# Queries and keys: the order of the last tiles, of two map loads and of two weight splits

## The chip, the cores and the metric

The kernel runs on all eight cores of one Trainium2 chip, each core on its own part of the tokens; the cores do not talk to each other. The time is device microseconds of the slowest core. A core has a matmul engine (TensorE, PE), a vector engine (VectorE, DVE), a scalar engine (ScalarE, ACT), GpSimd (POOL) and a queue engine (SyncE, SP) that issues most transfers. They run side by side and meet only at semaphores. All transfers of a core share 16 DMA engines.

## The reference

One pre-normalised layer with three attention branches that read one combined projection:

```python
h = rms_norm(x, norm_g[l])
p = jnp.einsum('btd,dc->btc', h, w_in[l])
(qa, ka, va, za, qb, kb, vb, zb, qc, kc, vc, zc, ga, gb, gc) = jnp.split(p, SPLIT_POINTS, axis=-1)
qa = rms_norm(qa.reshape(B, T, H_A, 2, HEAD_DIM), qk_gain_a[l, 0])   # and ka, qb, kb, qc, kc alike
oa = diff_attention(qa, ka, va, ...)          # 4 heads with 2 maps each, over all keys
ob = neighbourhood_attention(qb, kb, vb, ...) # 8 heads, near keys
oc = sliding_window_attention(qc, kc, vc, ...)# 8 heads on 2 key heads, near keys
m = sigmoid(ga) * (oa*silu(za) @ w_proj_a) + sigmoid(gb) * (...) + sigmoid(gc) * (...)
x = x + m @ w_out
```

The sequences have 2048 and 512 tokens of 1024 channels, all in float32.

## The kernel before, in words

Every fp32 product is made of three: each operand is split into a high part (rounded by an ACT copy) and a low part (the rest, by a POOL subtraction), and PE multiplies high by high, high by low and low by high. A product of one 128-column weight tile with the 1024 channels is 8 x 3 = 24 matmuls into one PSUM bank.

The stages follow one another: values; **queries and keys** (`stage_queries_keys`, about 128 to 394 us in the profile); attention A (`stage_attend_a`, from 394 us); neighbourhood attention; sliding window; merge. Between stages all engines meet at a barrier, so a stage ends with its slowest engine.

**Queries and keys.** The list `QK_TILES` gives the order of 25 weight tiles: per head of A one key tile and two query tiles, then four key tiles of B with a query tile after each, the key tile of C, and four z (gate) tiles. A tile is worked in blocks of tokens: key tiles of A in five blocks, of B and C in three (256, 384, 256 and 128, 384, 128 tokens wide), queries and z in one of 352. These are blocks 0 to 50; the last four are z and are only copied out, `count` is 47. For one of the other blocks m: PE makes the products and, two blocks later, two matmuls that sum the squares (L709, L710); ACT squares twice (L636, L639), takes the root (L648) and makes the high part (L656); DVE makes the low part of the square (L685), a reciprocal (L691) and a multiplication (L693); POOL makes the low part (L612); SP stores both parts to HBM (L576, L578).

Weights of tile n (tiles 0 to 24) go through `qk_weights`: SP loads them (L518) into one of two raw buffers, once tile n - 2 has been split by POOL; ACT makes the high part (L522) into one of three buffers, once PE has finished tile n - 3, and POOL the low part (L526). ACT and POOL do their part for tile n + 2 at the first block of tile n; on ACT the squares of that block stand ahead of it. SP's place for the load of tile n is ahead of the store of block `first[n-4] - 2`. All of SP's work, the stores too, is one list in program order.

At the end of the stage something is fetched for the next. The keys' tokens `turns` are no longer read once all key and value products are made, and are carved into a ring of split weights for "jobs" (products of the gates, z and later ones: `job_helpers`) and three buffers for the maps of attention A (`map_helpers`: two transfers of 512 KB of keys, L732, and four of 88 KB of queries, L736). Before the change, SP waits at block 44 for **all** blocks' products and for the A keys to be stored and loads map 0; at block 46 it waits for the last z weights to be split and loads the weights of job 0 (L1032) into the raw buffer `keep_x` that they leave; map 1 is loaded behind the last store. ACT and POOL split job 0 (L1042, L1049) there.

**Attention A.** A unit is 128 queries of one map pair. PE makes scores (L958, L959), between them quarter pieces of a job's 24 matmuls (L1060); DVE adds the distances (L852) and combines the two maps (L870); ACT takes exponents (L896), and in the same list makes the high part of the weights of later jobs and takes finished gates (L915); POOL scales a map (L833) and makes low parts of weights (L1049). PE does job 0 in step 0, job 1 in step 1, job 2 in step 2. Scores alternate between two PSUM buffers, so score n waits until DVE has read score n - 2. The low parts of jobs 1 and 2 were made on POOL at units 0 and 1 (`begun`); SP loads the weights of jobs 1, 2 and 3 ahead of the distances and values.

## Time and profile before

| | |
|---|---|
| Three runs | 842.34, 848.88 and 933.24 us, median 848.88 us |
| The profiled execution | 842.39 us; span of its slowest core (core 3) 840.6 us, the others 828.6 to 837.0 us |
| PE busy | 782.6 us, 93% of the span |
| DVE, ACT, POOL busy | 57%, 48%, 36% |
| Bytes moved | 121.28 MB per core, mean 144 GB/s |

PE is busy at nearly all times. In the picture of the span in 40 slices of 21 us the slice from 378 to 399 us has the only 6 of PE's row between the start and the end, and the next has also a TensorE clock below full in its part; that is where queries and keys give over to attention A.

### The profile page before, as it was taken

Reading aid. Unit: us, or ns where it says so; the run is one execution under the profiler, and the core shown is the slowest. Engines: PE = TensorE matmul, PEld = TensorE weight load, DVE = VectorE, ACT = ScalarE, POOL = GpSimd, SP = SyncE. Lnnn points to the kernel's source line nnn. Section 1 sums busy time; section 2 is a strip of 40 time slices with the busy share of each in tenths; the row PEclk is TensorE's granted clock in tenths of the full one; section 3 lists DMA queues with packets and bytes.
Section 4 is the critical chain, followed back from the end, with each engine's and each line's share of the span. In section 5 each row is a group of like instructions: output and inputs, shape, how many; then the busy total and the mean of one; then the engine's idle time right before and its main releaser. Section 6 shows DMA issues by size and latency. Waiting matters only on the chain. (4 is left out here: it accounts for less than half of the span.)

```text
span 840.6 us, 13172 instructions; the slowest of 8 cores (828.6 to 840.6 us)
## 1 busy us (share of the span) xinstructions
PE 782.6 (93%) x4906; PEld 737.6 (88%) x4906; DVE 480.9 (57%) x896; ACT 406.4 (48%) x795; POOL 302.8 (36%) x170
## 2 busy tenths in 40 slices
PE   5999999999999999996699999888899999999985
PEld 3788789999999999996588988888789998899985
DVE  3556532118878779972777777124445664846721
ACT  4533431034454456543476666444565667773420
POOL 4100032024354356544554443140013332557751
PEclk8999999999999999998899999998999999999998
DMA  6353334123453545559994562099947222325543
GB/s 195 125 166 139 112 86 132 76 91 107 138 150 106 153 140 167 168 196 231 289 219 113 142 157 73 27 263 253 226 135 225 79 76 76 96 82 149 164 138 112
DMA packets 64945, 121.28 MB, mean 144 GB/s; under 512 B 7281, under 2 KB 40305, under 8 KB 63474
## 3 DMA queue, kind: packets, MB, share of 16 engines
q1 hardware_dynamic: 61570, 108.38, 45.9%
q10 hardware_dynamic: 3312, 12.06, 4.9%
q8 instruction: 40, 0.66, 0.3%
q14 instruction: 23, 0.19, 0.1%
HBM read 95.57 MB, written 24.84 MB: 143 GB/s over the span
## 5 line engine op out<-in xcount | busy, mean ns | idle before, releaser
L1049 POOL TENSOR_TENSOR keep_turns<-keep_x,keep_turns 128x1024 fp32r<-128x1024 f32 (+1 forms) x43 | 88.5, 2061 | 163.3 <-ACT keep_turns L1042 163.3
L691 DVE RECIPROCAL qk_qk<-qk_qk 128x416 f32<-128x416 f32 (+4 forms) x47 | 111.0, 2362 | 22.0 <-ACT qk_qk L648 22.0
L526 POOL TENSOR_TENSOR early_lo<-keep_x,early_hi 128x1024 fp32r<-128x1024 f32 x25 | 60.4, 2414 | 72.1 <-ACT early_hi L522 72.1
L612 POOL TENSOR_TENSOR qk_qk_lo<-qk_qk,qk_qk_hi 128x416 fp32r<-128x416 f32 (+4 forms) x47 | 45.3, 963 | 77.0 <-ACT qk_qk_hi L656 77.0
L719 PE MATMUL qk_acc<-keep_turns,early_hi 128*128 128x416 f32 (+2 forms) x208 | 67.4, 324 | 0.9 <-PEq L142 0.9
L720 PE MATMUL qk_acc<-early_kv_lo,early_hi 128*128 128x416 f32 (+2 forms) x208 | 67.3, 324 | 0.0
L721 PE MATMUL qk_acc<-keep_turns,early_lo 128*128 128x416 f32 (+2 forms) x208 | 67.3, 324 | 0.0
L719 PE MATMUL qk_acc<-keep_q_hi,early_hi 128*128 128x352 f32 (+1 forms) x200 | 65.6, 328 | 1.1 <-POOL early_lo L526 1.0
L720 PE MATMUL qk_acc<-keep_q_lo,early_hi 128*128 128x352 f32 (+1 forms) x200 | 65.5, 327 | 0.0
L721 PE MATMUL qk_acc<-keep_q_hi,early_lo 128*128 128x352 f32 (+1 forms) x200 | 65.4, 327 | 0.0
L833 POOL TENSOR_TENSOR aa_prob<-aa_prob,aa_stat 128x2048 f32<-128x2048 f32 (+1 forms) x12 | 43.2, 3600 | 61.0 <-DVE aa_stat L886 61.0
L438 PE MATMUL val_pair<-early_hi,keep_turns 128*128 128x512 f32 (+1 forms) x152 | 59.3, 390 | 2.9 <-POOL early_lo L321 1.5
L636 ACT ACTIVATE keep_z_early<-qk_acc 128x416 f32<-128x416 f32 (+4 forms) x47 | 21.9, 466 | 75.5 <-PE qk_acc L721 70.6
L1042 ACT ACTIVATE keep_turns<-keep_x 128x1024 fp32r<-128x1024 f32 (+1 forms) x43 | 38.6, 897 | 40.9 <-PE mrg_acc L1060 21.6
L321 POOL TENSOR_TENSOR early_lo<-val_w_raw,early_hi 128x640 fp32r<-128x640 f32 (+1 forms) x12 | 18.4, 1541 | 110.2 <-ACT early_hi L275 110.1
L439 PE MATMUL val_pair<-early_lo,keep_turns 128*128 128x512 f32 (+1 forms) x152 | 57.6, 379 | 0.0
L440 PE MATMUL val_pair<-early_hi,early_kv_lo 128*128 128x512 f32 (+1 forms) x152 | 57.5, 378 | 0.0
L1049 POOL TENSOR_TENSOR keep_turns<-keep_w_raw,keep_turns 128x1024 fp32r<-128x1024 f32 (+1 forms) x21 | 42.1, 2006 | 36.3 <-ACT keep_turns L1042 36.3
L982 PE MATMUL aa_o_ps<-aa_turned,aa_v 128*128 128x128 f32 (+1 forms) x384 | 50.5, 274 | 2.9 <-ACT keep_o_a L911 2.9
L958 PE MATMUL aa_score<-keep_turns 128*128 128x512 f32 (+1 forms) x96 | 42.3, 441 | 10.7 <-PEq L550 5.6
L982 PEld LDWEIGHTS aa_o_ps<-aa_turned,aa_v 128*128 128x128 f32 x384 | 48.6, 191 | 4.2 <-issue 2.6
L896 ACT ACTIVATE aa_prob<-aa_prob,aa_stat 128x2048 f32<-128x2048 f32 (+1 forms) x24 | 48.0, 2000 | 5.3 <-DVE aa_stat L859 5.3
(205 smaller groups left out, 2169.3 us busy)
## 6 DMA issues: line engine op xcount, KB each, us to landing
keep_x<-in_w_qk SPq DMA_DIRECT2D x25, 512.0 KB, 5.1
keep_turns<-k_a SPq DMA_DIRECT2D x16, 512.0 KB, 7.0
keep_turns<-q SPq DMA_DIRECT2D x92, 88.0 KB, 6.3
keep_x<-in_w_mrg ACTq DMA_DIRECT2D x15, 512.0 KB, 4.2
keep_x<-in_x SPq DMA_DIRECT2D x12, 512.0 KB, 3.7
keep_x<-in_w_mrg SPq DMA_DIRECT2D x12, 512.0 KB, 4.6
keep_near<-in_bias_b SPq DMA_DIRECT2D x15, 320.0 KB, 10.5
v_a<-val_v_out SPq DMA_DIRECT2D x16, 256.0 KB, 2.7
```

The source lines that it names most:

```text
L438: pe.matmul(out, hi[:, k, cols], w_hi[:, k, w], start=(k == 0), stop=False)
L439: pe.matmul(out, hi[:, k, cols], w_lo[:, k, w], start=False, stop=False)
L440: last = pe.matmul(out, lo[:, k, cols], w_hi[:, k, w], start=False, stop=(k == KD - 1))
L526: pool_e.tensor_tensor(w_lo[n % n_w], w_raw[n % 2], w_hi[n % n_w].bitcast(F32), ALU.subtract).then_inc(w_low, 1)
L612: pool_e.tensor_tensor(qk_lo[m % 2][:, 0:w], qk[m % 2][:, 0:w], qk_hi[m % 2][:, 0:w].bitcast(F32), ALU.subtract).then_inc(lo_ready, 1)
L691: dve.reciprocal(r[:, 0:w], r[:, 0:w]).then_inc(inv_ready, 1)
L719: pe.matmul(out, w_hi[s][:, k, :], hi[:, k, cols], start=(k == 0), stop=False)
L720: pe.matmul(out, w_hi[s][:, k, :], lo[:, k, cols], start=False, stop=False)
L721: last = pe.matmul(out, w_lo[s][:, k, :], hi[:, k, cols], start=False, stop=(k == KD - 1))
L896: act.activation(p[0:r, :], p[0:r, :], ACT.Exp, bias=st[0:r, 4 + c:5 + c], accum_out=st[0:r, 6 + c:7 + c]).then_inc(exp_done, 1)
L982: last = pe.matmul(o_ps[:, 0:r], v[u // OWN % 2][:, m, :], turned[u % 2][:, m, 0:r], start=(m == 0), stop=(m == KEYS_A - 1))
L1049: pool_e.tensor_tensor(w_lo[j % n][:, 0:ks, :], raw[j % n][:, 0:ks, :], w_hi[j % n][:, 0:ks, :].bitcast(F32), ALU.subtract).then_inc(w_low, 1)
```

## The change

- The order of the tiles: the B and C keys are moved up, so that all keys (blocks up to 44) are done ahead of the last two query tiles (blocks 45 and 46). `keys_end` is 45.
- SP no longer waits for all products but for those of the keys, one block earlier in its list (43), and loads map 0; map 1 is loaded two blocks later (45), ahead of the last two stores.
- The weights of two jobs, 1 and 0, are loaded at the end of the list, behind all stores, each once the raw buffer is free. ACT splits job 0 ahead of the take of z block 49 and job 1 ahead of that of block 50; POOL makes both low parts within the stage.
- Attention A then loads jobs 2 and 3 only, and no longer splits job 1 in its step 0.

The number of products, splits and bytes is the same.

```diff
-            + [tile for n in range(4) for tile in (("k_b", n), ("q", 8 + n))] + [("k_c", 0)]
+            + [("k_b", 0), ("q", 8), ("k_b", 1), ("q", 9), ("k_b", 2), ("k_b", 3), ("k_c", 0), ("q", 10), ("q", 11)]
...
+    keys_end = first[[kind for kind, _ in QK_TILES].index("k_c") + 1]
...
-                if m == count - 3:
+                if m == keys_end - 2:
-                    sp.wait_ge(acc_ready, count)
+                    sp.wait_ge(acc_ready, keys_end)
                     for s in range(2):
                         sp.wait_ge(stored[s], 32 * len(range(s, n_stored_a, 2)))
                     ahead["maps"](sp, 0)
-                if m == count - 1:
-                    sp.wait_ge(w_low, len(QK_TILES))
-                    ahead["load"](sp)
+                if m == keys_end:
+                    ahead["maps"](sp, 1)
                 store(m)
-            ahead["maps"](sp, 1)
+            for n in (1, 0):
+                sp.wait_ge(w_low, len(QK_TILES) - n)
+                ahead["load"](sp, n)
...
-            pool_e.wait_ge(acc_ready, count)
-            ahead["low"](pool_e)
+            pool_e.wait_ge(acc_ready, keys_end)
+            for n in range(2):
+                ahead["low"](pool_e, n)
...
-                if m == len(blocks) - 1:
-                    ahead["high"](act)
+                if count + 2 <= m < count + 4:
+                    ahead["high"](act, m - count - 2)
...
-    begun = [[1], [2]] + [[] for n in range(steps - 1)]
+    begun = [[], [2]] + [[] for n in range(steps - 1)]
...
-                        load_w(sp, 2 * c + 1)
-                        if c == 0:
-                            load_w(sp, 2)
+                        load_w(sp, 2 + c)
...
-                    high_w(act, 1)
                     high_w(act, 2)
```

SP at the end of queries and keys, before: `keep_x<-in_w_qk` is a load of a tile's weights (here that of z tile 24, the last), `keep_turns` a map, `keep_x<-in_w_mrg` the weights of a job, the rest are stores.

```order
L518 DMA keep_x<-in_w_qk 128x1024 [waits keep_qk_w_low]
L576 DMA k_b<-qk_qk_hi 128x256 [waits qk_hi_ready]
L578 DMA k_b<-qk_qk_lo 128x256 [waits qk_lo_ready]
L576 DMA q<-qk_qk_hi 128x352 [waits qk_hi_ready]
L578 DMA q<-qk_qk_lo 128x352 [waits qk_lo_ready]
L732 DMA keep_turns<-k_a 64x2048 [waits qk_stored1,qk_stored0,qk_acc_ready]
```

The same place of the change, from the load of the z weights before the last (tile 23) on:

```order
L518 DMA keep_x<-in_w_qk 128x1024 [waits keep_qk_w_low]
L735 DMA keep_turns<-k_a 64x2048 [waits qk_stored1,qk_stored0,qk_acc_ready]
L735 DMA keep_turns<-k_a 64x2048
L739 DMA keep_turns<-q 64x352 x4
L577 DMA k_c<-qk_qk_hi 128x384 [waits qk_hi_ready]
L579 DMA k_c<-qk_qk_lo 128x384 [waits qk_lo_ready]
L518 DMA keep_x<-in_w_qk 128x1024 [waits keep_qk_w_low]
L577 DMA k_c<-qk_qk_hi 128x128 [waits qk_hi_ready]
L579 DMA k_c<-qk_qk_lo 128x128 [waits qk_lo_ready]
L735 DMA keep_turns<-k_a 64x2048 x2
L739 DMA keep_turns<-q 64x352 x4
```

The loads of the z tiles 23 and 24 stood ahead of the maps with two stores between; now map 0 stands between them, and both stand behind stores of C's keys.

SP from map 1 to the barrier, before (the first two rows store block 46):

```order
L576 DMA k_c<-qk_qk_hi 128x128 [waits qk_hi_ready]
L578 DMA k_c<-qk_qk_lo 128x128 [waits qk_lo_ready]
L732 DMA keep_turns<-k_a 64x2048 x2
L736 DMA keep_turns<-q 64x352 x4
L550 UNCONDITIONAL_BRANCH [waits qk_stored1,qk_stored0]
```

and in the change, behind map 1:

```order
L577 DMA q<-qk_qk_hi 128x352 [waits qk_hi_ready]
L579 DMA q<-qk_qk_lo 128x352 [waits qk_lo_ready]
L577 DMA q<-qk_qk_hi 128x352 [waits qk_hi_ready]
L579 DMA q<-qk_qk_lo 128x352 [waits qk_lo_ready]
L1032 DMA keep_x<-in_w_mrg 128x1024 [waits keep_qk_w_low] x2
L551 UNCONDITIONAL_BRANCH [waits qk_stored1,qk_stored0]
```

The last thing that SP issues ahead of the barrier was map 1, which nobody in this stage reads; it is now the weights of two jobs, which ACT and POOL split within it. (`keep_x<-in_w_mrg` of job 0 stood ahead of the store of block 46.)

## Rows read from the trace of the kernel before

**Rows 1.** The page: span of the slowest core, which is core 3.

```profile
span 840.6 us, 13172 instructions; the slowest of 8 cores (828.6 to 840.6 us)
```

**Rows 2.** Who waited for whom, PE, whole span: total, times, longest.

```profile
PE aa_score L958 <- PEq L550: 5.6, 1, 5.6
PE aa_score L958 <- DVE aa_stat L852: 5.1, 2, 4.8
PE aa_acc L1060 <- POOL keep_turns L1049: 1.5, 1, 1.5
```

**Rows 3.** The page, costliest groups: xcount | busy us, mean ns | idle before, releaser.

```profile
L612 POOL TENSOR_TENSOR qk_qk_lo<-qk_qk,qk_qk_hi 128x416 fp32r<-128x416 f32 (+4 forms) x47 | 45.3, 963 | 77.0 <-ACT qk_qk_hi L656 77.0
```

**Rows 4.** The timeline, PE: start, us, line, operation, tiles [idle before, releaser].

```profile
356.81 0.33 PE L719 MATMUL qk_acc<-keep_q_hi,early_hi 128*128 128x352 f32 x1
...
360.65 0.34 PE L709 MATMUL qk_side<-early_hi,early_head_ones 128*128 128x384 f32 x1
...
371.26 0.38 PE L719 MATMUL qk_acc<-keep_q_hi,early_hi 128*128 128x352 f32 x1
...
380.71 0.43 PE L719 MATMUL qk_acc<-keep_q_hi,early_hi 128*128 128x352 f32 x1 [1.00 <-POOL early_lo L526]
...
394.35 0.77 PE L958 MATMUL aa_score<-keep_turns 128*128 128x512 f32 x1 [5.64 <-PEq L550]
...
418.24 0.74 PE L958 MATMUL aa_score<-keep_turns 128*96 128x512 f32 x1 [4.84 <-DVE aa_stat L852]
...
430.02 0.47 PE L958 MATMUL aa_score<-keep_turns 128*128 128x512 f32 x1 [0.24 <-DVE aa_stat L852]
```

**Rows 5.** The timeline, SP's queue, 366 to 394 us.

```profile
366.17 0.43 SPq L518 DMA_DIRECT2D keep_x<-in_w_qk  x1
...
389.81 1.07 SPq L732 DMA_DIRECT2D keep_turns<-k_a  x2
390.94 2.45 SPq L736 DMA_DIRECT2D keep_turns<-q  x4
```

**Rows 6.** DMA issues from 365.5, 367, 384.7 and 397 us on: KB, us to landing.

```profile
keep_x<-in_w_qk SPq DMA_DIRECT2D x1, 512.0 KB, 5.6
...
keep_x<-in_w_qk SPq DMA_DIRECT2D x1, 512.0 KB, 8.2
...
keep_x<-in_w_mrg SPq DMA_DIRECT2D x1, 512.0 KB, 5.7
...
keep_x<-in_w_mrg ACTq DMA_DIRECT2D x1, 512.0 KB, 12.3
```

**Rows 7.** All transfers of line 1032, the jobs' weights: time to landing.

```profile
DMA to landing us min/median/max: 2.6/3.6/12.3
```

**Rows 8.** The timeline, POOL's splits of weights ahead of the barrier.

```profile
362.69 2.39 POOL L526 TENSOR_TENSOR early_lo<-keep_x,early_hi 128x1024 fp32r<-128x1024 f32 x1 [2.08 <-ACT early_hi L522]
...
391.68 2.34 POOL L1049 TENSOR_TENSOR keep_turns<-keep_x,keep_turns 128x1024 fp32r<-128x1024 f32 x1 [2.26 <-ACT keep_turns L1042]
```

**Rows 9.** The timeline, DVE, POOL and ACT in attention A, 403 to 427 us.

```profile
403.01 0.16 DVE L886 RECIPROCAL aa_stat<-aa_stat 128x1 f32<-128x1 f32 x1 [0.48 <-ACT aa_prob L896]
...
406.34 3.61 POOL L833 TENSOR_TENSOR aa_prob<-aa_prob,aa_stat 128x2048 f32<-128x2048 f32 x1
...
407.11 1.06 ACT L1042 ACTIVATE keep_turns<-keep_x 128x1024 fp32r<-128x1024 f32 x1 [1.89 <-DMA keep_x<-in_w_mrg]
...
412.26 2.37 POOL L1049 TENSOR_TENSOR keep_turns<-keep_x,keep_turns 128x1024 fp32r<-128x1024 f32 x1
...
412.36 4.42 DVE L870 SCALAR_TENSOR_TENSOR aa_prob<-aa_prob,aa_stat 128x2048 f32<-128x2048 f32 x1
...
422.53 1.06 ACT L1042 ACTIVATE keep_turns<-keep_x 128x1024 fp32r<-128x1024 f32 x1 [8.64 <-DMA keep_x<-in_w_mrg]
...
426.12 2.35 DVE L870 SCALAR_TENSOR_TENSOR aa_prob<-aa_prob,aa_stat 128x2048 f32<-128x2048 f32 x1
```

**Rows 10.** Stretch: us, busy of PE, PEld, DVE, ACT, POOL (instructions), clock, DMA share, GB/s.

```profile
404.84:418.24 13.40, 7.03 (x38) 6.07 (x37) 10.50 (x16) 5.99 (x8) 9.79 (x4) 0.91 1.04 274
```

More of the change, by code:

```diff
@@ L1643, in build_program @@
             load_map = map_helpers(t, maps)[-1]
-            ahead = {"load": lambda sp: load_w(sp, 0), "high": lambda act: high_w(act, 0),
-                     "low": lambda pool_e: low_w(pool_e, 0), "maps": load_map}
+            ahead = {"load": load_w, "high": high_w, "low": low_w, "maps": load_map}
             stage_queries_keys(nc, t, const, h, scratch, z, z_early[:, 2 * TQ:], store_last, values_stored, fetch_ahead, ahead)
```

## The prediction

> **What bounds the kernel now.** The page's first line gives the span of core 3, 840.6 us [rows 1]; the profiled execution took 842.39 us, so 1.8 us lie around the span. PE is busy for 93% of it, so only PE's waits and its clock can move the end much. The view of waits, PE alone, comes next: three of its lines belong to the place that the change touches [rows 2]. PE stood 5.6 us at the barrier behind queries and keys, 1.5 us for the low part of job 1's weights, and 4.8 us for DVE. The timeline gives the places: PE starts attention A at 394.35 us, ends job 1 at 413.40 us (418.24 - 4.84) and goes on only at 418.24 us [rows 4]. At 430.02 us, in step 3, it waits 0.24 us; from there PE sets attention A's pace, so what is won or lost by then stays in the span.
>
> What held the barrier is read in the queues. SP issued map 1 until 393.4 us (390.94 + 2.45) [rows 5], and POOL's low part of job 0 ended at 394.02 us (391.68 + 2.34) [rows 8]; PE started 0.33 us after the later one. The change takes map 1 off this end, but puts the weights of a second job on it.
>
> **The chain to the new barrier.** PE's work up to the z tiles is only reordered, so z tile 21 could start at 371.3 us as before [rows 4]. Block 45 now ends one query tile, 3.84 us (360.65 - 356.81) [rows 4], and two pairs of sums, an estimated 0.5 us, ahead of that: at 366.9 us. From there:
>
> 1. *Split of z 21.* ACT squares block 45, then makes the high part, POOL the low part. Before, this took from a query tile's end at 360.65 to 365.08 us (362.69 + 2.39), 4.4 us [rows 4, 8]. So it is ready at 371.3 us, just in time: 0.
> 2. *Load of z 23.* SP issues it only behind the store of block 42, whose low part stands on POOL behind z 21's split and, 128 columns wide, takes less than the mean of 0.96 us [rows 3]; with an estimated 0.4 for it and 0.3 for the issue the load goes out at 372.0 us. Before, it went out at 366.17 us [rows 5]. It lands 5.6 us later, as that one did [rows 6]: 377.6 us. ACT's 1.06 [rows 9] and POOL's 2.4 us [rows 8] give 381.1 us. PE gets there at 379.6 us, waits 1.5 us (before 1.0 us, at 380.71 [rows 4]), and ends z 23 at 385.0 us.
> 3. *Load of z 24.* Map 0 stands between: 1.07 + 2.45 = 3.5 us of issue [rows 5]. Then comes the store of block 43; the load goes out at 376.8 us. Behind a map it lands after 5.7 us (job 0's before) to 8.2 us (z 24's before) [rows 6]; I take 6.3, nearer to the one that stood behind a map: 383.1 us, split at 386.6 us. PE waits 1.6 us and ends z 24 at 390.5 us; before it ended at 394.35 - 5.64 = 388.7 us [rows 4].
> 4. *The last store.* POOL makes block 45's low part behind z 24's split, until 387.5 us. Block 46's root, reciprocal and product come out at about the same time, and its high and low part add an estimated 0.5 and 1.0 us: 389.1 us. Only behind this store stand the loads of the jobs: 389.5 and 389.9 us. Before, job 0's stood ahead of the last store.
> 5. *Their split.* Landing 5.7 us, the row of the same line behind a map [rows 6]: 395.6 us. Floor: the line's median of 3.6 us [rows 7]; ceiling: the 8.2 us of z 24's load [rows 6]. High part 1.06, low part 2.34 twice, since both are POOL's [rows 8]: 401.3 us. With 0.33 us PE starts attention A at **401.6 us, 7.2 us later** than before, having stood 11 us instead of 5.6.
>
> Two query stores now stand behind map 1; they land while POOL still splits, so they cost 0 (up to 2 us if that cover went).
>
> For step 5 the Trainium skill (DMA: Bandwidth & Descriptors, Anatomy of one DMA) gives 2.0 us plus bytes over 436 GB/s for a transfer. By it the two loads, 1.05 MB together, would land after an estimated 4.4 us, and the sum would be 1.7 us less; the 5.6 and 8.2 us of 512 KB here [rows 6] do not follow it.
>
> **What attention A gives back.** I count from its start S (before: 394.35).
>
> - *Job 1's weights* are ready: PE's wait of 1.5 us goes [rows 2], and job 1 ends at S + 17.5 instead of S + 19.0.
> - *ACT* no longer makes job 1's high part in step 0, and its 1.9 us wait for job 3's load [rows 9] goes, since map 1 and job 1 are out of the queue: the exponent behind it comes 1.9 us sooner.
> - *DVE's combination* (L870) took 4.42 us from 412.36 us, while POOL's L1049 ran until 414.63 us; with POOL idle it took 2.35 us [rows 9]. It ended 2.15 us after POOL did: next to nothing of it went on beside POOL. POOL lost time at job 1's low part: the reciprocal that releases its scaling ended at 403.17 us, the scaling began at 406.34 us [rows 9]. Now POOL scales from S + 8.8 to S + 12.4 and makes the low parts of jobs 2 and 3 until S + 17.2. DVE is held until then and ends at S + 19.4, before at S + 22.4. PE's scores come 1.5 us after: S + 20.9, before S + 23.9. **3.0 us won**; PE still waits 3.4 us there.
> - *Clock.* Behind its waits of 5.64 and 4.84 us PE's first score matmul took 0.77 and 0.74 us, behind 0.24 us it took 0.47 us [rows 4]: it came back on the lower of its two levels. Over the 13.40 us that the longer part of the second wait fills, the granted clock was 0.91 [rows 10]. Whether a wait of 3.4 us does this too no row here tells. Bounds: nothing, or about 1.9 us (4 us at half rate) won. I take nothing, since 3.4 is nearer to 4.84 than to 0.24.
> - *Job 4's weights* held ACT for 8.64 us until 422.53 us [rows 9], after 12.3 us of transfer [rows 6]. Map 1 and job 1 are 1.9 MB less in the queue; at 274 GB/s [rows 10] that is 7 us. I take 6: they come at S + 22, no longer late for step 2's exponent. Step 3 then starts when PE is ready: S + 20.9 and 11.4 us, or 9.8 us at full clock (before 430.02 - 418.24 = 11.8), so S + 32.3; before S + 35.7. **3.4 us won** in all; 5.0 at best, 1.5 at worst (the wait for job 1 alone).
>
> On DVE and POOL the Trainium skill (SBUF — State Buffer, Who interferes with whom) says that a VectorE instruction with two SBUF inputs and a GpSimd one that reads SBUF shut each other out for the whole instruction. By that rule the combination ends at an estimated S + 19.5, and the trace agrees (2.15 us after POOL's end, 2.35 us alone). Were it only slowed to half, it would end at S + 18.4 and another 1 us would be won.
>
> **Sum.** 842.4 + 7.2 - 3.4 = **846.2 us**, against the profiled execution. The median of the three runs, 848.88 us, is 6.5 us above that execution and another run was 842.34; 846 lies between. About 2% (17 us) is what a measurement of this kernel can tell from no change, so this is a forecast of "within 2%", a little on the slow side.
>
> **The rivals.**
>
> - *The transfers are quick* (chance 0.2, not slower). If every load here lands in the median 3.6 us [rows 7], z 23 waits for nothing, z 24 0.4 us, block 46's low part is ready at 386.5, the jobs' weights land at 390.9 and POOL ends at 396.6 us: S is 397.0, 2.6 us later. With 3.4 to 5.0 us won that is 840.0 to 841.6 us, **840.8**. For it: 3.6 is a median of 64 transfers. Against it: those in this stretch took 5.6 to 8.2 us [rows 6]. It decides when the jobs' weights land before 392 us. It is never worth 2%.
> - *SP's list backs up* (0.2, slower). One mechanism: z 23, map 0, z 24, map 1 and the job weights stand in one list, each behind work that waits for the landing before it. With 8.2 us for each load z 23 is split at 383.7, z 24 at 388.6, the jobs' loads go out at 391.9 and S is 406.3, 12.0 us late; ACT and POOL then have jobs 2 to 4 late as before, and only 1.5 us come back: 842.4 + 12.0 - 1.5 = **852.9 us**. It decides from landings over 7 us on. For it: 8.2 and 12.3 us [rows 6].
> - *Half of the gain doesn't come* (0.1): PE's wait for job 1 goes, but DVE stays held by the same low parts on POOL, so 1.5 of 7.2 us come back: 848 us.
>
> The forecast itself has 0.5 and runs from 843 to 849 us (one end of the landings or of the gain at a time).
>
> **Range and chances.** To hold 8 in 10 the range takes in most of both rivals: 838 to 855 us. Faster by over 2% would need 831 us; no case comes there: 0.03 for what I have not seen. Slower by over 2% would need more than twice the second rival's price: 0.05. Within 2%: 0.92.
>
> **What would show it.** PE's wait at the barrier grows to about 11 us, ended by POOL's low part of job 1; z 23 and z 24 wait 1 to 2 us each for POOL; their loads go out at 372 and 377 us with map 0 between; the 1.5 us wait for L1049 is gone; that for L852 is 3 to 4 us; step 3 starts 32 us after the first score. I am wrong if PE waits less than 7 us at the barrier or starts attention A before 397 us (the first rival), or if a new wait appears later than 32 us into attention A.

## The result, and the profile after

The changed kernel took 850.75 us in the median of 14 runs (848.07 to 869.64), the kernel before 845.12 us in 14 runs beside it. In some executions of either kernel the cores of one half of the chip run at a lower clock and the time is some per cent longer; the medians count these, three of 14 before and one of 14 after, while the ratio is that of the others alone. It is **1.0086, 95% interval 1.0067 to 1.0104: 7.3 us slower**. That is far under the 2% named ahead, and yet the interval leaves out 1: the change is a small loss, not "no change". 846.2 us were forecast, 3.8 us above the profiled execution of the kernel before.

The profiled execution took 850.75 us. Rows of its page and of PE's waits first (the page's groups: xcount | busy us, mean ns | idle before, releaser; the waits of core 0: us in total, times, longest):

```profile
span 849.0 us, 13172 instructions; the slowest of 8 cores (835.2 to 849.0 us)
...
L722 PE MATMUL qk_acc<-keep_q_hi,early_hi 128*128 128x352 f32 (+1 forms) x200 | 66.6, 333 | 7.8 <-POOL early_lo L526 7.6
...
PE aa_score L958 <- PEq L551: 7.2, 1, 7.2
PE aa_score L958 <- DVE aa_stat L853: 4.4, 2, 3.6
```

Against [rows 2]: the wait for job 1's weights (1.5 us) is gone, DVE's went from 5.1 to 4.4, the barrier's from 5.6 to 7.2 (the profiled core is core 3 before and core 0 after). New is the wait of the z tiles for their split weights, 7.6 us in two pieces. The timeline of PE has them in their places (start, us, line, operation, tiles [idle before, releaser]), as [rows 4] has those of before:

```profile
381.90 0.43 PE L722 MATMUL qk_acc<-keep_q_hi,early_hi 128*128 128x352 f32 x1 [1.74 <-POOL early_lo L526]
...
391.88 0.66 PE L722 MATMUL qk_acc<-keep_q_hi,early_hi 128*128 128x352 f32 x1 [5.87 <-POOL early_lo L526]
392.34 0.49 PE L723 MATMUL qk_acc<-keep_q_lo,early_hi 128*128 128x352 f32 x1
...
395.73 0.32 PE L723 MATMUL qk_acc<-keep_q_lo,early_hi 128*128 128x352 f32 x1
...
404.87 0.77 PE L958 MATMUL aa_score<-keep_turns 128*128 128x512 f32 x1 [7.21 <-PEq L551]
...
425.74 0.47 PE L958 MATMUL aa_score<-keep_turns 128*96 128x512 f32 x1 [3.56 <-DVE aa_stat L853]
...
426.69 0.63 PE L959 MATMUL aa_score<-keep_turns 128*96 128x512 f32 x1
...
438.99 0.47 PE L958 MATMUL aa_score<-keep_turns 128*128 128x512 f32 x1 [0.86 <-DVE aa_stat L853]
```

z 23 waited 1.7 us, z 24 5.9 us. The first half of z 24 then ran at the lower clock (0.49 us a matmul for 0.32): z 24 took 5.8 us instead of 3.9. Attention A starts at 404.87 us and its fourth unit (step 3) 34.1 us later.

What kept z 24 is in SP's queue (start, us to issue):

```profile
372.27 0.43 SPq L518 DMA_DIRECT2D keep_x<-in_w_qk  x1
372.83 1.15 SPq L735 DMA_DIRECT2D keep_turns<-k_a  x2
374.02 2.62 SPq L739 DMA_DIRECT2D keep_turns<-q  x4
376.68 0.60 SPq L577 DMA_DIRECT2D k_c<-qk_qk_hi  x1
377.33 0.71 SPq L579 DMA_DIRECT2D k_c<-qk_qk_lo  x1
378.08 0.55 SPq L518 DMA_DIRECT2D keep_x<-in_w_qk  x1
...
390.26 0.33 SPq L577 DMA_DIRECT2D q<-qk_qk_hi  x1
...
394.42 0.32 SPq L579 DMA_DIRECT2D q<-qk_qk_lo  x1
394.78 1.12 SPq L1032 DMA_DIRECT2D keep_x<-in_w_mrg  x2
```

The two loads leave where the forecast put them (372.0 and 376.8). The landings of the first and the second, from the DMA issues at these two times:

```profile
keep_x<-in_w_qk SPq DMA_DIRECT2D x1, 512.0 KB, 6.0
...
keep_x<-in_w_qk SPq DMA_DIRECT2D x1, 512.0 KB, 10.2
```

And what ACT and POOL did with them, and with the jobs' weights behind:

```profile
388.35 1.06 ACT L522 ACTIVATE early_hi<-keep_x 128x1024 fp32r<-128x1024 f32 x1 [8.31 <-DMA keep_x<-in_w_qk]
...
392.89 0.50 ACT L659 ACTIVATE qk_qk_hi<-qk_qk 128x352 fp32r<-128x352 f32 x1 [2.30 <-DVE qk_qk L696]
...
401.79 1.06 ACT L1042 ACTIVATE keep_turns<-keep_x 128x1024 fp32r<-128x1024 f32 x1 [8.05 <-DMA keep_x<-in_w_mrg]
...
403.09 1.05 ACT L1042 ACTIVATE keep_turns<-keep_x 128x1024 fp32r<-128x1024 f32 x1
...
402.99 4.67 POOL L1049 TENSOR_TENSOR keep_turns<-keep_x,keep_turns 128x1024 fp32r<-128x1024 f32 x2 [8.59 <-ACT keep_turns L1042]
```

ACT stands 8.3 us in its own list for z 24's weights; behind them in that list are the roots and high parts of the last two query blocks. So their stores leave at 390 to 394 us, and behind these the jobs' loads at 394.8.

One more reading decides how this is to be counted. POOL's two low parts run from 402.99 to 407.66 us, but attention A starts at 404.87. The second one by itself:

```profile
405.29 2.36 POOL L1049 TENSOR_TENSOR keep_turns<-keep_x,keep_turns 128x1024 fp32r<-128x1024 f32 x1
```

On all eight cores A starts 1.88 us behind the start of the first low part, which is still running, and 0.42 us ahead of the second, which so runs in attention A and not within the stage: **the barrier does not wait for POOL's low parts to end** (the kernel opens its blocks with `no_gpsimd_drain=True`). What A does follow is ACT: it starts 0.73 us behind the end of ACT's second high part (404.14 us on core 0). What the barrier waited for in the kernel before is shown by SP's own waits at the barrier, first before, core 3, then after, core 0 (us in total, times, longest):

```profile
SPq L550 <- PEq L550: 0.2, 1, 0.2
```

```profile
SPq L551 <- PEq L551: 8.0, 1, 8.0
SPq L551 <- DMA q<-qk_qk_lo: 0.6, 1, 0.6
```

Before, SP waited for nobody, on all eight cores: its issues of map 1 end at 393.39 us [rows 5] and A starts 0.96 us later, and 0.96 or 0.97 us later on each of the eight, while the end of job 0's low part lies anywhere from 0.7 us ahead of A's start to 0.2 us behind it. SP's list set the barrier, not job 0's split. After, SP stands 6.7 to 8.2 us for the other engines, which wait for the job weights.

**All cores.** Single cores mislead here: in the kernel before, four cores start A at 390.3 to 391.6 us and four at 394.4 to 396.6, and the profiled core 3 is of the late ones. So I compare means of the eight cores of one profiled execution each. "z waits" are PE's waits at the z tiles, S the first score of attention A, step 3 the first score of its fourth unit, counted from S. The last columns are the ratio to the kernel before and its 95% interval, from timed runs.

| kernel | z waits | S | step 3 | S + step 3 | span | ratio | interval |
|---|---|---|---|---|---|---|---|
| before | 0.3 | 393.3 | 35.2 | 428.5 | 834.4 | 1 | |
| changed | 6.5 | 403.0 | 32.6 | 435.6 | 841.7 | 1.0086 | 1.0067 to 1.0104 |
| tile order alone | 3.9 | 397.0 | 34.6 | 431.6 | 837.2 | 1.0034 | 1.0014 to 1.0054 |
| two jobs alone | 0.4 | 395.3 | 33.0 | 428.3 | 833.4 | 0.9988 | 0.9964 to 1.0013 |
| order and two jobs | 3.3 | 400.5 | 32.8 | 433.3 | 839.5 | 1.0055 | 1.0031 to 1.0079 |
| changed, map 0 behind z 24's load | 3.9 | 402.9 | 33.0 | 435.9 | 842.0 | 1.0080 | 1.0053 to 1.0108 |
| changed, one job | 6.6 | 400.2 | 35.5 | 435.8 | 842.2 | 1.0092 | 1.0059 to 1.0125 |
| changed, job loads early | 5.8 | 401.2 | 32.1 | 433.3 | 838.1 | 1.0040 | 1.0015 to 1.0066 |
| changed, z 24 loaded by ACT | 4.9 | 401.9 | 32.2 | 434.1 | 843.5 | 1.0100 | 1.0075 to 1.0126 |

Forecast were S + 7.2 and 3.4 back, 3.8 us in all; measured are S + 9.7, 2.6 back, 7.1 in all, and the span 7.3 us longer. What lies behind step 3 is the same in both (405.9 and 406.1 us): **the whole loss is in hand by step 3**. Over the kernels of this table that remainder runs from 404.8 to 409.4 us, so single profiles are good to 1 or 2 us, and I use them for places and the ratios for verdicts. S itself differs between the cores of one execution by 3 to 8 us (396.6 to 404.7 us with order and two jobs), so 1 us between two means of S shows nothing by itself.

### The profile page after: what moved, and what is told of

Read it like the earlier page. It is cut to its first block and busy times, and to the rows that moved or that the text cites. A ratio compares the mean times of both kernels' runs of the same rounds, so it can differ in the third digit from the quotient of the medians.

```text
span 849.0 us, 13172 instructions; the slowest of 8 cores (835.2 to 849.0 us)
## 1 busy us (share of the span) xinstructions
PE 784.2 (92%) x4906; PEld 738.0 (87%) x4906; DVE 475.7 (56%) x896; ACT 405.1 (48%) x795; POOL 302.3 (36%) x170
## 5 line engine op out<-in xcount | busy, mean ns | idle before, releaser
L958 PE MATMUL aa_score<-keep_turns 128*128 128x512 f32 (+1 forms) x96 | 42.1, 438 | 11.6 <-PEq L551 7.2
```

## The experiments

Theory B: the new tile order and what SP's list puts ahead of z 24's weights make them late. Rival C: the second job's split ahead of the barrier is the loss. Rival D: what attention A gives back is the term that was wrong.

**1. The tile order alone.** The kernel before with the new `QK_TILES`, nothing else:

```
-            + [tile for n in range(4) for tile in (("k_b", n), ("q", 8 + n))] + [("k_c", 0)]
+            + [("k_b", 0), ("q", 8), ("k_b", 1), ("q", 9), ("k_b", 2), ("k_b", 3), ("k_c", 0), ("q", 10), ("q", 11)]
```

> The kernel before with one line changed: the order of the tiles (all keys ahead of the last two query tiles). Maps and jobs stay where they were. In the changed kernel PE waited 6.5 us for POOL's splits of z 23 and z 24 (mean of the cores), before 0.3 us. Theory A (map 0 stands in SP's list and in the DMA queue ahead of z 24's load, and starves it): here the load of z 24 has no map ahead, so these waits come to 1 to 2.5 us, attention A starts at most 2 us later than before, and the time is 0 to +2 us. Theory B (six one-block tiles in a row are too short for a load and a split, whatever else is in the queue): the waits stay at 5 us or more, attention A starts 5 us or more later and the time is +5 us or more.

1.0034 (1.0014 to 1.0054): S 3.7 us later, z waits 3.9 us. That lies between the two theories, nearer to B. With six tiles of one block in a row a tile lasts 4 us, but its weights need a load, a high and a low part, and only two raw buffers are there to start early. The trace has it in the leaving and not in the landing: z 24's load leaves at 377.0 us in the mean of the cores where it left at 369.9, and takes about as long (7.4 and 7.0 us). This is the largest single part.

**2. Map 0 behind z 24's load**, in the changed kernel:

```
-                if m == keys_end - 2:
+                if m == keys_end - 1:
```

> The changed kernel with map 0 issued one block later in SP's list, so that z 24's load stands ahead of it; nothing else moved. Theory A: z 24's load lands in 5 to 7 us instead of 10, PE's waits for the z splits fall from 6.5 to 2 us, no spell at half clock in z 24; attention A starts 4 to 6 us earlier than in the changed kernel and the time falls from +7 to about +2 us. Theory B: the waits stay above 5 us and the time at +6 us or more. If the wait only moves (the jobs' weights then land later, behind both maps), the waits for z fall but PE's wait at the barrier grows from 6.4 us by as much, and the time stays at +6 us or more.

1.0080 (1.0053 to 1.0108). The z waits fall from 6.5 to 3.9 us, short of the 2 of theory A, and nothing is won: the barrier wait grows from 6.4 to 9.5 us and S stays (402.9). z 24's weights land 2.7 us sooner in the mean, but the last job's load leaves only 1.0 us sooner (393.2 for 394.2), and takes 6.6 us to land for 5.7. Both maps' issues still stand ahead of the last two blocks' stores in SP's list (on core 0 map 1's end at 388.65 us and the first store leaves at 388.71): the map only changed its place in the list.

**3. The changed kernel with one job ahead**, job 1 loaded and split as before:

```
-            for n in (1, 0):
-                sp.wait_ge(w_low, len(QK_TILES) - n)
-                ahead["load"](sp, n)
+            sp.wait_ge(w_low, len(QK_TILES))
+            ahead["load"](sp, 0)
```

> The changed kernel without the second job ahead: job 1 is loaded and split in attention A as before, job 0 is loaded behind the last store. Orders of tiles and maps are the changed ones. Theory C (the second job costs its low part on POOL, 2.3 us, and 0.5 MB in the queue ahead of the barrier, and pays 2.6 us in attention A): attention A starts 2.5 to 4 us earlier than in the changed kernel, PE has its 1.5 us wait for job 1 back and step 3 starts 35 us after the first score instead of 32.6, so the time is that of the changed kernel within 1.5 us. Theory D (the second job is what makes the changed kernel slow): the time falls to +2 us or less over the kernel before.

1.0092 (1.0059 to 1.0125). S is 2.7 us sooner and step 3 comes 2.9 us later behind it.

**4. Two jobs ahead, alone**, in the kernel before (old order, old places of the maps):

```
                 if m == count - 1:
-                    sp.wait_ge(w_low, len(QK_TILES))
-                    ahead["load"](sp)
+                    for n in (1, 0):
+                        sp.wait_ge(w_low, len(QK_TILES) - n)
+                        ahead["load"](sp, n)
```

> The kernel before with the second job alone: job 1's weights are loaded and split within queries and keys, at job 0's old place in SP's list; order of tiles and places of maps as before. Theory C: attention A starts 2 to 3 us later (POOL's second low part), and 2.6 us come back by step 3: time 0 to +1 us. Theory D: attention A starts 5 us or more later, time +3 us or more.

0.9988 (0.9964 to 1.0013). S 2.0 us later, step 3 2.2 us sooner. Runs 3 and 4 settle rivals C and D: the second job costs the barrier 2.0 to 2.7 us and pays 2.2 to 2.9 us, in either order. It is neither the loss nor a gain that can be told from nothing. The rows of run 4, core 3:

```profile
392.53 4.68 POOL L1048 TENSOR_TENSOR keep_turns<-keep_x,keep_turns 128x1024 fp32r<-128x1024 f32 x2 [4.00 <-ACT keep_turns L1041]
...
394.41 0.77 PE L957 MATMUL aa_score<-keep_turns 128*128 128x512 f32 x1 [6.13 <-PEq L550]
```

A starts 1.88 us behind the start of the first low part, as in the changed kernel (402.99 and 404.87) and on every core of both, though POOL works for 4.68 us; with one job it is 0.57 or 0.58 us on all cores of run 3. So the second split itself costs the barrier 1.3 us, ACT's 1.06 us and little more, not POOL's 2.34; what is above that in the 2.0 to 2.7 us goes with the second load.

**5. The job loads as early as their buffers allow**, in the changed kernel:

```
                 if m == keys_end:
+                    sp.wait_ge(w_low, len(QK_TILES) - 1)
+                    ahead["load"](sp, 1)
                     ahead["maps"](sp, 1)
+                if m == keys_end + 1:
+                    sp.wait_ge(w_low, len(QK_TILES))
+                    ahead["load"](sp, 0)
```

> The changed kernel with one edit on SyncE: job 1's weights are loaded ahead of map 1, as soon as z23's split has freed their buffer, and job 0's ahead of the second-last block's stores, as soon as z24's split has freed its own, instead of both behind the last store. Theory B1 (what ends the stage in the changed kernel is when these two loads leave, at 394.8 us on core 0, kept back by the stores of the last two query blocks, which in turn wait behind ScalarE's high part of z24): job 0's load leaves 2 to 3 us sooner, attention A starts 2 to 3 us sooner than in the changed kernel (about 400.3 for 403.0 in the mean of the cores), the wait for z24 stays at about 6 us, ratio to the kernel before about 1.006 for 1.0086. Theory B2 (the transfers share one stream, and the order of the loads on the queue is only traded against the maps and stores): the start of A stays within 1 us, ratio 1.008 to 1.010.

1.0040 (1.0015 to 1.0066), about half of the loss back. On core 0 job 0's load leaves some 3 us sooner (it was the second of the two issued from 394.78 us on, in 1.12 us together), and ACT has it 3.4 us sooner than at 401.79:

```profile
392.36 0.43 SPq L1034 DMA_DIRECT2D keep_x<-in_w_mrg  x1
...
398.43 1.06 ACT L1044 ACTIVATE keep_turns<-keep_x 128x1024 fp32r<-128x1024 f32 x1 [5.46 <-DMA keep_x<-in_w_mrg]
```

In the means S is 1.8 us sooner, a little under the forecast of 2 to 3. The place of the jobs' loads behind the last stores is a real part of the loss, and the ratio lies under the 1.006 that was expected.

**6. z 24's weights on ACT's queue**, in the changed kernel, so that neither map 0 nor stores stand ahead of them in a list:

```
+                if m == first[len(QK_TILES) - 5]:
+                    load_weights(act, len(QK_TILES) - 1)
```

> The changed kernel with one edit: the load of z24's weights is issued by ScalarE, right behind its high part of z22, so that neither map 0's six issues nor the stores stand ahead of it on its queue. It waits for GpSimd's split of z22 as before, which ended at 375.7 us on core 0, where SyncE issued the load at 378.1. Theory Q (its place on SyncE's queue makes z24's weights late): the load leaves at about 375.7 and lands in 6 to 7 us as z23's did, so by 382.5; the wait for z24 falls from 4 to 5 us to under 1, the last query blocks' roots and high parts on ScalarE come 5 us sooner, and A starts 4 us sooner than in the changed kernel; ratio about 1.004. Theory R (the rate of all transfers together is the limit at that time, 260 to 300 GB/s): the load leaves sooner and lands hardly sooner, the wait for z24 stays at 3 to 5 us, ratio 1.006 to 1.009.

1.0100 (1.0075 to 1.0126), and theory Q (z 24's place in SP's list makes its weights late) falls; theory R (all transfers share one rate) had 1.006 to 1.009. The load leaves sooner than at 378.08 and takes as long as before, on core 0:

```profile
376.83 0.39 ACTq L518 DMA_DIRECT2D keep_x<-in_w_qk  x1
...
387.24 1.06 ACT L522 ACTIVATE early_hi<-keep_x 128x1024 fp32r<-128x1024 f32 x1 [6.25 <-DMA keep_x<-in_w_qk]
```

**7. Both maps at the very end**, behind all stores and both jobs' loads, in the changed kernel:

> The changed kernel with both maps loaded at the very end of SyncE's list, behind all stores and both jobs' loads. Theory R (z24's weights are late because of the maps' bytes, 1.4 MB each, which share the transfers' rate with them whatever queue or order they have; with the load on ScalarE's own queue they still took 9 to 10 us): with no map under way z23's and z24's weights land in 3 to 5 us, the waits for them together fall from 6.5 us to under 2, TensorE ends z24 at about 391 instead of 396.6 and the last stores and the jobs' loads leave 4 to 6 us sooner; the barrier then waits for the maps' issues, so A starts at 398 to 401. Rival (the tile order alone makes them late, through when the buffers come free): the waits stay at 3.9 us, as they were in the run with the order alone.

1.0107 (1.0075 to 1.0139). PE now stands for the maps behind the barrier, as it must, so the time says little; what counts is z 24's landing. On core 0 it is out at 377.88, and its landing and the issue of the last store are:

```profile
keep_x<-in_w_qk SPq DMA_DIRECT2D x1, 512.0 KB, 5.1
...
389.19 0.32 SPq L579 DMA_DIRECT2D q<-qk_qk_lo  x1
```

The time to landing of z 24's 512 KB, mean of the eight cores of one execution (shortest and longest), was as follows, beside PE's waits for z 23 and z 24 together. "Ahead" is what had been issued but had not landed when the load left, "behind" what was issued before it landed, both in MB and counted from every transfer's issue and landing:

| kernel | where the map's 1.4 MB are | ahead | behind | landing | z waits |
|---|---|---|---|---|---|
| maps last (run 7) | none near | 0.5 | 0.1 | 5.9 (4.8 to 7.3) | 2.4 |
| before | none near; 1.0 MB of distances ahead | 2.0 | 0.5 | 7.0 (5.7 to 8.6) | 0.3 |
| tile order alone (run 1) | right behind the load | 0.5 | 1.5 | 7.4 (6.1 to 9.5) | 3.9 |
| map 0 behind z 24 (run 2) | right behind the load | 0.2 | 2.1 | 7.3 (5.6 to 9.2) | 3.9 |
| changed | one ahead of it, one 4.6 us behind | 2.1 | 1.5 | 9.4 (8.5 to 10.2) | 6.5 |
| loaded by ACT (run 6) | one ahead, on the other queue | 1.8 | 1.9 | 10.1 (9.5 to 10.6) | 4.9 |

Landing and waits fell less than theory R expected (3 to 5 us, waits under 2), but the waits fell below the rival's 3.9 us, and the table bears the theory out: transfers under way share a rate, whatever queue they come from. Against run 7, 1.4 MB more *behind* the load go with 1.5 us more to landing (run 1), 1.5 MB more ahead of it with 1.1 (before), both together with 3.5 (changed). It need not be a map: in the kernel before, the distances of attention A did it, and PE hardly waited, as the load had left 7 us sooner. The fit in the Trainium skill (DMA: Bandwidth & Descriptors, Anatomy of one DMA) is one of transfers that GpSimd issues; carried over to this load of SyncE's it gives an estimated 3.2 us. The quickest of the 48 loads of this table took 4.8 us, with stores under way beside it.

**8. Map 1 one place forward**, in the kernel before:

```
                     ahead["load"](sp)
+                    ahead["maps"](sp, 1)
                 store(m)
-            ahead["maps"](sp, 1)
```

> The kernel before with one edit: map 1 is loaded ahead of the last block's store instead of behind it. Theory M (SyncE's issues of map 1, 39.4 us long chain ended at 393.39 us on core 3, 0.96 us ahead of A's first score on every core looked at, set the barrier, not the split of job 0, which GpSimd ends as late as 394.0 but whose end the barrier does not wait for): A starts 1.5 to 2.5 us sooner, then 0.6 us behind the start of job 0's low part; ratio about 0.998. Rival (the low part's end at 393.9 sets it): the start of A stays at 393.3 in the mean of the cores, ratio 1.000.

("39.4 us long chain" in this text is a slip; the issues take 3.6 us.) 1.0053 (1.0029 to 1.0077): slower, against theory M as well as its rival; S is 4.4 us later. What ended the stage is told by SP's queue and its waits, core 3:

```profile
389.94 0.54 SPq L576 DMA_DIRECT2D k_c<-qk_qk_hi  x1
390.52 0.69 SPq L578 DMA_DIRECT2D k_c<-qk_qk_lo  x1
...
SPq L550 <- DMA k_c<-qk_qk_lo: 7.4, 1, 7.4
```

The last store, 64 KB, now stands behind the map and needs 8 us to land, and SP waits for that before the barrier: it does so on all eight cores, for 6.2 to 7.4 us. In the kernel before, map 1, which nobody in the stage reads, was the right thing to put last: its landing isn't waited for.

**9. Both places at once**: job 0's weights in the buffer that comes free first, map 1 forward, and job 1 loaded ahead of the barrier but split at the start of attention A, where ACT and POOL would stand.

> The kernel before, tile order unchanged, with: job 0's weights in the raw buffer that comes free first, loaded right behind map 0; job 1's weights loaded ahead of map 1; map 1 ahead of the last store; and of the splits only job 0's ahead of the barrier, job 1's high part the first thing that ScalarE does in attention A and its low part the first of GpSimd's, while both would stand. Theory C with theory M (the second job's split costs the barrier 1.3 us and is free behind it; SyncE's issues of map 1 end the stage before, A starts 0.96 us behind them): A starts at about 390.5 in the mean of the cores (393.25 before), its third unit 21.0 us and its fourth 32.6 to 33.0 later (23.6 and 35.2 before), ratio 0.992 to 0.995, the only one so far under 0.997. Rival (TensorE's or the transfers' total sets the time, so that what is won here is given back in A): start sooner but the fourth unit at the same time as before, ratio 0.998 to 1.001.

1.0027 (1.0006 to 1.0047). Step 3 does come 32.3 us behind S, but S is 5.2 us later for the reason of run 8 (SP waits 6.9 to 7.7 us for the last store on all eight cores).

**10. Map 0 behind a store**, in the kernel before:

```
-                if m == count - 3:
+                if m == count - 2:
```

> The kernel before with one edit: map 0 is loaded ahead of the second-last block's store instead of ahead of the third-last's. In the kernel before, SyncE's own list ends the stage on all eight cores (its wait at the barrier is 0.2 us), and that list is kept by a chain: map 0 (378.9 to 382.5 us on core 3), the third-last block's store behind it, landed at 388.5, ScalarE's last high part, which waits 5.5 us for that landing since it writes the same buffer, the last store at 388.9, map 1 until 393.4. Theory K (this chain through the store's landing sets the start of A): the store leaves before map 0 and lands in 2 to 3 us, the last store leaves at about 386 instead of 389, A starts 1 to 3 us sooner, ratio 0.997 to 0.999. Rival (job 0's weights, now behind map 0 in time, or the last store's landing take the chain's place, as the last store's landing did when map 1 went ahead of it): start of A within 1 us of the kernel before or later, ratio 0.999 to 1.003.

1.0006 (0.9990 to 1.0022), S about 1 us later. ACT's wait for the store's landing is gone, first before, then here, core 3 each:

```profile
388.58 0.31 ACT L656 ACTIVATE qk_qk_hi<-qk_qk 128x128 fp32r<-128x128 f32 x1 [5.48 <-DMA k_c<-qk_qk_lo]
```

```profile
384.81 0.31 ACT L656 ACTIVATE qk_qk_hi<-qk_qk 128x128 fp32r<-128x128 f32 x1 [0.37 <-DVE qk_qk L693]
...
395.49 1.06 ACT L1042 ACTIVATE keep_turns<-keep_x 128x1024 fp32r<-128x1024 f32 x1 [8.85 <-DMA keep_x<-in_w_mrg]
```

The second row has what took its place: job 0's weights, 7.5 us in landing where they took 5.7 [rows 6]. The rival was right; theory K named a wait that was real and worth nothing.

**11. Built anew from runs 9 and 10**: map 1 last again, map 0 behind the store, job 0's load ahead of map 0, job 1 split in attention A.

> The kernel before, tile order and map 1 where they were, with map 0 ahead of the second-last store, job 0's weights in the raw buffer that comes free first and loaded ahead of map 0, job 1's loaded ahead of the last store, and job 1 split at the start of attention A. Theory K with theory C: A starts 1.5 to 3 us sooner than in the kernel before (390.5 to 391.8 in the mean for 393.25), its third unit 21.0 us and its fourth 32.3 us later (23.6 and 35.2), all of it 4 to 6 us, ratio 0.993 to 0.996. Rival (as in the run before this one): the start of A no sooner, and only what attention A gives back stays, ratio 0.997 to 1.000.

0.9995 (0.9975 to 1.0016): level, where 0.993 to 0.996 were expected. S is 3.4 us later, now through the last store's landing (SP waits 1.9 to 3.5 us for it), and step 3 comes 32.9 us behind it.

**12. Order and two jobs, maps where they were.** The missing corner of the table:

> The changed kernel with the maps put back where the kernel before has them: map 0 ahead of the third-last block's store, map 1 behind the last one, both jobs' loads ahead of the last block's stores. It is the sum of the two parts that ran alone (the tile order: start of A 3.7 us later than before; two jobs ahead: 2.0 us later). Theory S (the parts add, and the maps' advance is what makes the rest of the changed kernel's 9.7 us): start of A at 398.5 to 399.5 in the mean of the cores, waits for z23 and z24 3.9 us together, fourth unit 32.6 us later, ratio 1.002 to 1.005. Rival (order and two jobs hinder each other, since both loads leave only behind z24's late split, and the maps' place is nothing): start of A at 401.5 or later, ratio 1.007 to 1.010.

1.0055 (1.0031 to 1.0079), S 400.5: between the two expectations. Order (3.7) and jobs (2.0) add to 5.7 us, together they take 7.3; the 1.6 us between are within what the cores scatter. The maps' advance goes with the other 2.4 of the 9.7 us.

**13. Map 2 into the idle time.** After twelve runs one thing fitted almost too well: from 390 to 408 us the changed kernel's transfers stand idle for some 40% of the time in the mean of the cores, and over the kernels run so far the span rose with the idle time from 366 to 414 us (added up over stretches of 6 us, one minus the mean DMA share, shares over one taken as one: 4.1 us before, 6.9 with the order alone, 10.8 in the changed kernel). First the changed kernel, then this run, core 0 (stretch: us, busy of PE, PEld, DVE, ACT, POOL, clock, DMA share, GB/s). The edit loads map 2, which attention A loads otherwise, behind the jobs' weights:

```
                 ahead["load"](sp, n)
+            ahead["maps"](sp, 2)
```

```profile
396.00:402.00 6.00, 1.66 (x11) 1.36 (x9) 0.00 (x0) 0.21 (x1) 0.00 (x0) 1.00 0.62 176
402.00:408.00 6.00, 3.13 (x9) 2.78 (x10) 0.94 (x2) 3.78 (x5) 4.67 (x2) 0.53 0.13 29
```

```profile
396.00:402.00 6.00, 0.00 (x0) 0.00 (x0) 0.00 (x0) 1.83 (x3) 0.64 (x1) 0.83 0.99 213
402.00:408.00 6.00, 4.76 (x16) 4.22 (x17) 1.33 (x5) 2.16 (x3) 4.04 (x2) 0.60 0.91 286
```

> The changed kernel with map 2 (1.4 MB, whose place in the old keys is free by then as well) loaded at the end of the stage, behind both jobs' loads, instead of in attention A. Theory T (the transfers bound the stretch, and what the changed kernel loses is the time in which they stand idle, 390 to 408 us): the start of A stays at about 403 in the mean of the cores, since the issues end at about 400, but all that A loads (job 2's to 4's weights, its distances and values) lands 3 to 5 us sooner after it, the fourth unit comes at 30 to 31.5 us behind the start (32.6 in the changed kernel), ratio 1.003 to 1.006 for 1.0086. Rival P (the start of A alone counts, what it finds in A is bound by TensorE's and GpSimd's own work): the fourth unit at 32.3 to 32.8, ratio 1.008 to 1.010, or worse if map 2's transfers delay the jobs' weights ahead of the barrier.

**1.0131 (1.0104 to 1.0158): slower still.** The idle time is filled, step 3 comes 1.2 us sooner behind S (31.4), and S is 2.7 us later (405.7), although map 2 is issued *behind* the jobs' loads: on core 0 ACT has job 0's weights 8.5 us after the row of their issue (391.64 to 400.17), in the changed kernel 7.0 us (394.78 to 401.79). Theory T had step 3 right and S and the time wrong: filling the idle transfers did not win the loss back, and here it made it larger. Span and S + step 3 do not agree well here (3.7 and 1.5 us), so part of the 4 us between the ratios stays unexplained.

**14. The same in the version of run 5:**

> The same addition to the version whose job loads leave as soon as their buffers come free (start of A at 401.2, fourth unit 32.1 behind it, ratio 1.004). Theory T: the transfers' idle time between 396 and 408 is filled, start of A 401 to 402, fourth unit 30 to 31.5 behind it, ratio 1.000 to 1.002. Rival P: ratio 1.004 to 1.006.

1.0062 (1.0032 to 1.0091), which can't be told from the 1.0040 of run 5 and is outside the 1.000 to 1.002 of theory T. S 400.4 and step 3 31.3: 1.5 us sooner in sum than run 5, and not seen in the time. The changed order was not brought level with the kernel before.

## Why the prediction went wrong, step by step

The outline held: a split just in time, loads behind stores, a longer way to the barrier, less given back than taken. The direction "a little slow" was right, and the chance of 0.92 for within 2% met a ratio inside it. But the forecast was no measurable change, and a slowdown came: 7.3 us where 3.8 stood. Three of its steps failed: the landing of z 24's weights (3), what the barrier waits for in the new kernel (5) and in the old (6). By its steps:

1. *Split of z 21, just in time*: no wait of PE there. Right.
2. *Load of z 23*: out at 372.27 (372.0), landed after 6.0 (5.6), wait 1.74 (1.5). Right.
3. *Load of z 24*: **the step that failed.** Out at 378.08 (376.8), landed after 10.2 us, where I took 6.3 and held 8.2 for the top: wait 5.87 us instead of 1.6. Run 7 and the table under it show the share of the maps: 5.9 us with none near, 7.4 with one behind, 9.4 with one ahead and one behind. The row that I leaned on, job 0's 5.7 us, stood behind a map too, but only 1.4 MB had not landed when it left, and map 1 came in its last microsecond (389.81 us, landing at 390.5). Here it was 2.1 MB, all of map 0 among them, and map 1 was issued from 382.65 us on, 5.6 us ahead of the landing. z 23's 512 KB are not the reason: on cores 1, 2, 4 and 5 they had landed before z 24's load left, and it took 9.1 to 9.8 us there. The wait also brought the lower clock for half of z 24, 1.9 us, which the forecast left out of this stage though its own [rows 4] had shown it behind waits of 4.8 us and more.
4. *The last store*: 394.4 instead of 389.1 us. It follows from 3: ACT stood in its own list for z 24's weights, ahead of the last query blocks. In run 7, where these weights landed at 383.0 us on core 0 as forecast (383.1), the last store left at 389.19. Run 2 shows that the landing is not all of it: 2.7 us sooner there gave 1.0 us, as SP's own list held the stores. Run 5 shows that the jobs' loads need not have waited for that.
5. *The split of the jobs*: landing 5.7 forecast, 6.2 measured on core 0 and 5.7 in the mean of the cores for the load that ended it. But from ACT's first high part to A it took 3.1 us instead of 6.1: **the second step that failed**. The barrier doesn't wait for POOL's low parts, and what opened it was ACT. This error of 3 us has the other sign and, by luck, hid part of the one in 3: with 6.1 us A would have started at 407.9 us on core 0, where 401.6 was forecast and 404.87 came. PE's wait at the barrier, forecast at 11 us, was 7.2 us (6.4 in the mean); a wait under 7 was named as the sign of the first rival, but it was short because PE came late from z 24, and not because the loads were quick. The formula cited at this step from the Trainium skill (DMA: Bandwidth & Descriptors, Anatomy of one DMA) is a fit of transfers that GpSimd issues, and these loads are SyncE's; the sum did not rest on it.
6. *What held the barrier before*: read as POOL's low part (0.33 us ahead of A) where it was SP's issue of map 1 (0.96 us ahead, on each core). Two ends lay 0.6 us apart on the one core that was read; on core 6 the low part ended 0.15 us behind A's start, while SP's issues ended 0.96 or 0.97 us ahead of it on all eight. And the start of that core, 394.35 us, lies 1.1 us above the mean of the eight, so the mean start of the changed kernel, 403.0 us, is 9.7 us late against the mean and only 8.6 against core 3.
7. *The gain in attention A*: 2.6 us for 3.4, by the mechanisms named. Job 1's wait is gone; the one wait for DVE in step 2 is 3.56 us (3.4 forecast), and step 2 came 21.0 us behind S (20.9, from 23.6 before in the mean). The gain up to step 2 is 2.6 us for 3.0, 0.3 of it because core 3 started from 23.9. Job 4's share, 0.4 us, didn't come: on core 0 its weights reached ACT 26.6 us behind S, not 22. Of the clock the forecast took nothing. The first matmul behind the 3.56 us took 0.47 us, the upper level, but the fourth 0.63 (rows above): the lower one came a little later, and step 2 lasted 11.6 us in the mean where it had lasted 11.7. Nothing was won.

The rival "SP's list backs up" (0.2, 852.9 us) was nearest: its mechanism, each load behind work that waits for the landing before it, is what happened, and its 8.2 us for a load is nearest to the 9.4 measured for z 24. It had z 24 split at 388.6 (391.83 came), the jobs' loads out at 391.9 (394.8) and S 12.0 us late (9.7 in the mean, 10.5 on core 0 against core 3). "The transfers are quick" is out, since the jobs' weights landed at 401.8 us and not before 392, and so is "half of the gain doesn't come", since 2.6 us came and not 1.5.

What stays open: whether order and jobs together really cost more than the two alone; why map 2 in the idle time cost 4 us rather than 1.5; and whether any order of these loads beats the kernel before. Two jobs alone (0.9988), run 11 (0.9995) and run 10 (1.0006) reach it and none gets past it.

## What to carry to other kernels

Price a transfer by what else is under way when it leaves, ahead *and* behind, on any queue; a median of the same line is a price for quiet places. Ahead of a barrier, find who ends last by that engine's own waits, on more than one core, and put last what nobody waits for: here that was a map, and each try to use its place for something that is waited for cost what it won. When a stage is worked just in time, look at what stands behind the waiting instruction in the same engine's list, since that is what comes late next.

## What the runs showed of the hardware that I had not expected

- A barrier opened while GpSimd was in the first of two low parts (402.99 us, 2.34 us long; A at 404.87), and 2.8 us before the second ended (407.66). POOL's spans are rough, but the second needs ACT's high part, which ended at 404.14, and takes 2.4 us.
- A transfer is slowed by one issued behind it: 512 KB took 7.4 us (6.1 to 9.5) with 1.4 MB right behind, 5.9 us (4.8 to 7.3) without.
- A second queue did not help: the same load took 10.1 us from ACT's and 9.4 from SP's (run 6).
- A 64 KB store took 8 us to land behind a map (run 8).
- Behind waits of 4.84 us and 5.87 us TensorE's first matmul was already at the lower clock (0.74 us for a score, 0.66 us for one of 352 columns); behind 3.56 us the first score took 0.47 us and the fourth 0.63. The length of the wait alone doesn't tell it: behind 1.94 us the first matmul of z 24 took 0.66 us (run 12, core 6), behind 3.33 us 0.42 (run 1, core 1).
